# The last chunk of the output weights ahead of the last low columns, and another order of the routing's tail

## The diff under test

The load of chunk 3 of `w_out` no longer waits for the last low columns of `mixT`; the high half of that chunk is made ahead of the third block's high columns; the low half of chunk 2 is made one step later, between the last two adds to `mixT`. The third block's low columns and the constants of the routing come after the first add to `x`. In the tail, the logits of the last tile are issued ahead of `placed` of the tile before it (whose ranks, like those of the last, now lie in another bank), the low half of the first expert's gate weights comes behind the tables, and the gather buffers are zeroed on ScalarE instead of GpSimd.

```diff
         def RB(t):
-            return pq[:, 0, 128 + t % 2 * NE:128 + (t % 2 + 1) * NE]
+            bank, c = (pq, 128) if t < NT - 2 else (pw, 0)
+            return bank[:, 0, c + t % 2 * NE:c + (t % 2 + 1) * NE]
...
             for t in range(NX2):
                 residual_in(t)
+            weights(N_WO + 3, cols(proj[2], 3 * CW))
             sp.wait_ge(mx_lo, NG)
-            weights(N_WO + 3, cols(proj[2], 3 * CW))
             sp.dma_start(gF[:, :], norm_ffn.to_broadcast([128, D])).then_inc(ld_r, 16)
...
             ranks(NT - 2)
             normed(NT - 1)
+            logits(NT - 1)
             placed(NT - 2)
-            logits(NT - 1)
             ranks(NT - 1)
...
+                            if p == 1 and n == 2:
+                                split_hi(N_WO + 3, 1, 1, lds(N_WO + 3), back=4)
                             high_cols((f_hi, mx_hi)[p], (oT, mixT)[p], n)
                             if p == 0 and n == 1:
                                 gate_rows(1, 0)
-                            if p == 1 and n == 1:
+                            if p == 1 and n == 0:
                                 split_hi(N_WO + 2, 0, 0, lds(N_WO + 2), back=4)
-            split_hi(N_WO + 3, 1, 1, lds(N_WO + 3), back=4)
...
             split_hi(N_MOE + 1, 1, 1, lds(N_MOE + 1))
+            for i in range(NX2):
+                act.wait_ge(st_x[i], st_x0[i] + turn(NT - 1))
+            act.wait_ge(n_h, NT)
+            for x in xg:
+                i_ = copy(x[:, :], C("mcaus")[:, 127:128].to_broadcast([128, D]))
+            i_.then_inc(r_a, 1)
...
                             split_out_lo(c - 2)
+                        if p == 1 and (c, f) == (3, 4):
+                            split_lo(N_WO + 2, 0, 0)
                         if c == 3 and f % 2 == 1:
                             if p == 0:
                                 low_cols(f_hi, NT, oT, n, f_lo)
                             else:
-                                low_cols(mx_hi, 0, mixT, n, mx_lo)
-                                if n == 1:
-                                    split_lo(N_WO + 2, 0, 0)
-
-            ve.wait_ge(mx_lo, NG)
+                                if n < 2:
+                                    low_cols(mx_hi, 0, mixT, n, mx_lo)
+
             io = C("iota")
-            ve.memset(LG[:, :, :], -3e38)
...
+            def routing_constants():
+
+                ve.wait_ge(mx_lo, NG)
+                ve.memset(LG[:, :, :], -3e38)
...
                     ve.tensor_tensor(xc, xc, ZB[q % 2][0:n, 0:CW], ALU.add).then_inc(o_ev, 1)
+                    if q == 0:
+                        low_cols(mx_hi, 0, mixT, 2, mx_lo)
+                        routing_constants()
...
             rank(NT - 2)
-            split_lo(N_MOE, 0, 0)
             best_group(NT - 1)
...
             ve.nop().then_inc(r_v, 1)
+            split_lo(N_MOE, 0, 0)
             split_lo(N_MOE + 1, 1, 1)
...
-                ve.wait_ge(r_a, 1)
+                ve.wait_ge(r_a, 2)
...
-            for i in range(NX2):
-                gp.wait_ge(st_x[i], st_x0[i] + turn(NT - 1))
-            gp.wait_ge(n_h, NT)
-            for x in xg:
-                gp.memset(x[:, :], 0.0)
-            gp.drain()
+            gp.wait_ge(r_a, 1)
```

More of the change, by code:

```diff
@@ L2243, in _ @@
                             else:
-                                low_cols(mx_hi, 0, mixT, n, mx_lo)
-                                if n == 1:
-                                    split_lo(N_WO + 2, 0, 0)
-            ve.wait_ge(mx_lo, NG)
+                                if n < 2:
+                                    low_cols(mx_hi, 0, mixT, n, mx_lo)
             io = C("iota")
-            ve.memset(LG[:, :, :], -3e38)
[L2251 to L2259, removed]
+            def routing_constants():
+                ve.wait_ge(mx_lo, NG)
+                ve.memset(LG[:, :, :], -3e38)
+                ve.memset(LE[:, :, :], 0.0)
+                ve.memset(onesf[:, :], 1.0)
+                ve.memset(Ac[:, 0, :], 0.0)
+                ve.tensor_scalar(thr[:, :], io[:, 0:8], 128.0, 128.0, ALU.mult, ALU.add)
+                ve.memset(big[:, :], float(2 ** 17))
+                ve.tensor_copy(vt[:, 0, :], C("tokid"))
+                ve.scalar_tensor_tensor(out=vt[:, 1, :], in0=C("valid"), scalar=float(T), in1=C("tokid"),
+                                        op0=ALU.mult, op1=ALU.add)
+                ve.drain()
             def bc(a, shape, *at):
```

## The program it belongs to

```
x = x + (sigmoid(g_a) * A + sigmoid(g_b) * B) @ w_out          # 1024 x 1024
hx = _rmsnorm(x, norm_ffn)
g_logits = hx @ w_group + b_group; grp = argmax(g_logits)       # 4 groups
e_logits = hx @ w_router + b_router                             # 4 x 8 experts
top_v, top_i = lax.top_k(in_grp, 2)                             # two experts of the best group
order = argsort(flat_e)                                         # rows by expert
ys = (silu(xs @ w_gate_e[e]) * (xs @ w_up_e[e])) @ w_down_e[e]  # 32 experts
```

## Where the time went without the edit

| what | value |
|---|---|
| time, median of 3 (lowest to highest) | 1825.82 us (1824.31 to 1826.85) |
| profiled execution: time, span | 1827.07 us, 1825.4 us |
| TensorE matmul busy | 1672.5 us (92%) |
| VectorE, ScalarE, GpSimd busy | 885.9 us (49%), 717.4 us (39%), 231.6 us (13%) |
| mean granted TensorE clock | 0.963 |
| TensorE's wait ahead of the third output chunk, for VectorE's add to `x` | 8.16 us |
| TensorE's wait for the first gathered rows | 7.88 us |

### Its profile

The page is one execution under the profiler, slowest core; times in us unless marked ns, Lnnn a source line. Parts: engine busy times, 40 slices in busy tenths (PEclk is TensorE's granted clock), DMA queues, the critical chain, the costliest instruction groups (busy, mean ns, idle before and its releaser), DMA issues.

```text
span 1825.4 us, 31524 instructions
## 1 busy us (share of the span) xinstructions
PE 1672.5 (92%) x12219; PEld 1539.1 (84%) x12220; DVE 885.9 (49%) x1771; ACT 717.4 (39%) x1250; POOL 231.6 (13%) x241
## 2 busy tenths in 40 slices
PE   5999999999999999999999979999799599999980
PEld 4998998989988989888887869999799499999870
DVE  6523224123123111655666632344444699898867
ACT  5433223222232221344444431222211378888762
POOL 3001002001002135000000000000000222334320
PEclk7999999999999999999999989999899699999995
DMA  6023304304114526232222232224322599999987
GB/s 192 24 73 125 96 24 137 107 29 157 59 38 136 166 91 192 72 113 69 69 65 75 85 117 87 86 74 140 108 109 92 183 336 375 372 375 375 361 300 286
DMA packets 141571, 272.46 MB, mean 149 GB/s; under 512 B 36068, under 2 KB 106988, under 8 KB 129132
## 3 DMA queue, kind: packets, MB, share of 16 engines
q1 hardware_dynamic: 105088, 210.70, 33.4%
q0 software_dynamic: 16880, 40.27, 6.2%
q10 hardware_dynamic: 19488, 19.87, 3.3%
HBM read 223.16 MB, written 65.51 MB: 158 GB/s over the span
## 4 chain that ended last, share of the span: by engine, by line
PE 71%; DMA 12%; DVE 8%; ACT 4%; issue 3%; DVEq 1%; ACTq 0%; POOL 0%; SPq 0%; POOLq 0%
PE pb L799 18%; PE pb L801 16%; PE pb L800 16%; DMA stage<-in_w_gate_e 9%; DVE wlo L1801 2%; PE pq L1157 2%; PE pw L1133 2%; PE pq L885 2%; PE pw L902 2%; ACT whi L1367 1%; PE pb L1143 1%; DVE xr L2524 1%; PE pw L799 1%; PE pq L895 1%; PE pw L800 1%
## 5 line engine op out<-in xcount | busy, mean ns | idle before, releaser
L799 PE MATMUL pb<-aTh,wlo 128*128 128x352 f32 x1152 | 385.9, 335 | 18.6 <-DVE aTl L2206 8.4
L801 PE MATMUL pb<-aTh,whi 128*128 128x352 f32 x1152 | 371.9, 323 | 0.0
L800 PE MATMUL pb<-aTl,whi 128*128 128x352 f32 x1152 | 371.9, 323 | 0.0
L799 PE MATMUL pb<-whi,aTl 128*128 128x256 f32 (+1 forms) x1040 | 305.3, 294 | 13.6 <-DVE x L2337 8.2
L800 PE MATMUL pb<-wlo,aTh 128*128 128x256 f32 (+1 forms) x1040 | 295.6, 284 | 0.0
L801 PE MATMUL pb<-whi,aTh 128*128 128x256 f32 (+1 forms) x1040 | 294.2, 283 | 0.0
L799 PEld LDWEIGHTS pb<-aTh,wlo 128*128 128x128 f32 x1152 | 218.1, 189 | 49.7 <-issue 32.8
L1801 DVE TENSOR_TENSOR wlo<-stage,whi 128x2048 fp32r<-128x2048 f32 x72 | 164.6, 2287 | 145.9 <-ACT whi L1367 145.8
L799 PEld LDWEIGHTS pb<-whi,aTl 128*128 128x128 f32 (+1 forms) x1040 | 196.6, 189 | 29.8 <-DVE x L2337 8.4
L800 PEld LDWEIGHTS pb<-aTl,whi 128*128 128x128 f32 x1152 | 218.8, 190 | 0.0
L801 PEld LDWEIGHTS pb<-aTh,whi 128*128 128x128 f32 x1152 | 218.2, 189 | 0.0
(11 more groups left out here) (406 smaller groups left out, 2916.1 us busy)
## 6 DMA issues: line engine op xcount, KB each, us to landing
stg<-in_w_down_e SPq DMA_DIRECT2D x32, 1024.0 KB, 14.5
stage<-in_w_in SPq DMA_DIRECT2D x30, 1024.0 KB, 5.6
stage<-in_w_gate_e SPq DMA_DIRECT2D x16, 1024.0 KB, 15.1
stage<-in_w_up_e SPq DMA_DIRECT2D x16, 1024.0 KB, 15.0
stg<-in_w_gate_e SPq DMA_DIRECT2D x16, 1024.0 KB, 15.2
stg<-in_w_up_e SPq DMA_DIRECT2D x16, 1024.0 KB, 14.9
zg_scratch<-go ACTq DMA_DIRECT2D x48, 176.0 KB, 1.9
sgt<-zg_scratch SPq DMA_DIRECT2D x16, 528.0 KB, 3.5
```

What stands on the lines that cost most here:

```text
L799: pe.matmul(out, ll, rh, start=first, stop=False)
L800: pe.matmul(out, lh, rl, start=False, stop=False)
L801: return pe.matmul(out, lh, rh, start=False, stop=last)
```

## Forecast, written ahead of the run

Where the output projection begins, the chain of waits through the last weight chunk's load, ScalarE's high half and VectorE's low half binds, not TensorE; about 9 + 2.4 = 11.3 us gained gives 1814.5 us, range 1811 to 1819.5.

## On the chip

Change in run time: -0.69%.

The changed kernel takes 1815.14 us (median of 5, 1811.94 to 1817.10) beside 1826.85 us before (median of 5); the ratio is 0.9931, 95% interval 0.9918 to 0.9945, or about 12.6 us less (0.0069 x 1826.85; the interval is 10.0 to 15.0 us, and the two medians differ by 11.7 us). One of the five executions of the kernel before took 3895.78 us, the other four 1824.31 to 1828.73 us, and the ratio is taken without it. The profiled execution took 1817.10 us, with a span of 1815.7 us and a mean granted clock of 0.966.

The account below looks back on a forecast made before the run.

Parts of the forecast that it names:

- The low half of the last chunk: VectorE's part of the last output weight chunk: ends near 1289.7 us instead of 1299.45, 9.7 us earlier.
- The second add: Second add to x on VectorE, behind the low columns (3.16 us) and constants (0.8 us): ends near 1294.5 us.
- the fourth chunk's matmuls: Last output chunk on TensorE, 2.8 us of matmuls at full clock: ends near 1297.5 us.
- Later tiles: Tiles after the first: every one is TensorE-bound and keeps the first tile's gain of 8 to 9.7 us.
- the feared case of a stream that does not move: Expert weights' stream stays, low clock lasts into the second tile, norm's loads late: about 1830 us; chance of slower 0.02.
- The gain in the front: Gain up to the first tile's transposes, kept by later tiles: about 9 us, between 8 and 9.7.
- the lower end, 8 us: Smallest gain at the first tile's transposes, by the clock granted: they start at 1306.5 us instead of 1314.2.
- the upper end: Largest gain at the first tile's transposes, 9.7 us: they start at 1304.5 us instead of 1314.2.
- the loads of the norm and the router: Issued from 1293.3 us behind the low columns, last lands 9.8 us later, near 1303; first norm ends at 1304.5.
- the earliest time forecast: TensorE reaches the first tile's transposes at 1304.5 us at the earliest, at 1306.5 at the latest.
- The tail: Logits end at 1434.1 us rather than 1436.5, 2.4 us less, limited by the transposes and their copy.
- two things that stood ahead of the logits' first use: In the tail: a 2.21 us instruction overlapping GpSimd's memsets (twin 0.22 us) and a 2.28 us low half, both to go.

## Looking back

### Why the prediction was right, and which term was too small

**The outcome and its main cause.** The change made the kernel faster, 1815.14 us where 1814.5 us was forecast. That the two lie 0.6 us apart is partly luck: the forecast started from 1825.82 us, the kernel before measured 1826.85 us beside the change, and the gain was larger than forecast. The main cause is that the last chunk of the output weights is loaded ahead of the last low columns and no longer behind them, so that its low half is ready some 6 to 10 us earlier and TensorE's wait of 8.16 us, for an add that queues behind it, shrinks to 0.90 us with the load alone and 1.55 us with the whole change. With this load alone moved ahead, and all else as before, the kernel took 1817.10 us beside 1827.64 us (ratio 0.9946), and the stretch from the last branch projection to the last add to `x`, called the front here, fell from 145.58 to 136.71 us; with the whole change it fell to 135.01 us.

**Where these 10.57 us come from.** Up to the first tile's transposes TensorE needed 33.12 us before (1280.95 to 1314.07 us), 24.27 us with the load alone moved and 22.50 us with the whole change. Its waits in that stretch came to 3.25 + 8.16 = 11.41 us before, 3.25 + 0.90 = 4.15 us with the load alone, and 1.04 + 1.55 + 1.34 + 0.30 = 4.23 us with the whole change. So the load takes away all of the waiting that goes, 7.3 us. The remaining 3.4 us are the same 144 matmuls of the output projection and the gaps between them in less time: 21.71 us before, 20.12 us with the load alone, 18.27 us with the whole change. That is mostly the clock. After its wait of 8.16 us TensorE was granted half the clock (0.50 from 1300 to 1305 us, that is 1.2 GHz), and after the wait of 3.25 us a mean of 0.66 from 1285 to 1290 us (0.50 in the run with the load alone moved); after the changed kernel's waits, none above 1.55 us, it stayed at 1.00 (2.4 GHz). The new order of the splits leaves as much waiting as the load alone does (4.23 and 4.15 us); it has short waits in place of the one of 3.25 us ahead of the projection, and its 1.7 us come by the clock. That the clock by itself lengthens the stretch was shown by giving TensorE spare matmuls in the two waits of the kernel before, whose results nothing reads: VectorE's wait stayed, the clock stayed at 1.00, and the front fell by 2.7 us. The Trainium skill, "TensorE: Matmul & The Clock Gate", section "What's actually happening", says that TensorE's clock is gated to half when it has been idle and released by activity; the trace agrees, with 0.50 behind the wait of 8.16 us and 1.00 behind those of 1.55 us and less.

**The steps that held.** The low half of the last chunk was forecast to end 9.7 us earlier; measured from the last branch projection it ended 8.55 us after it instead of 18.50 us, 9.95 us earlier. The second add was forecast near 1294.5 us and the end of the fourth chunk's matmuls near 1297.5 us; less the 3.1 us by which this profile runs late from before the change, they came at 1294.3 and 1297.5 us. Later tiles kept the gain (10.62 us at the first tile's transposes, 10.57 us at the last add), and the expert weights' stream moved along with the gather: from the tables to the end the kernels need 380.8 and 381.2 us, so the feared case of a stream that does not move did not come.

**The term that was too small.** The gain in the front was put at about 9 us, between 8 and 9.7 by the clock; it measured 10.57 us in this profile and 11.1 us (145.58 - 134.47) when the part of the change ahead of the tail was made alone. Two steps made it too small. First, the lower end, 8 us, allowed for a low clock; it never fell in the changed stretch (granted clock 1.00 from 1280 to 1310 us of the changed profile). Second, the upper end rested on the loads of the norm and the router, which were forecast to land 9.8 us after they are first issued, as they had before, where the last of them went out 5.9 us after the first; now it went out 3.5 us after it (1296.06 to 1299.54 us), the first went out 0.4 us sooner than forecast, and VectorE was released by the last one 9.2 us after the first issue (1296.06 to 1305.24 us). With the front part alone that took 7.5 us (1292.64 to 1300.13 us), and TensorE did not wait for the norm at all. In the changed kernel the norm waited for a load, 2.81 us on VectorE, as forecast, but it held TensorE for 0.30 us only, and the transposes came about 1 us sooner than the earliest time forecast (1306.58 - 3.13 us for 1304.5 us).

**The tail.** The tail is the stretch from the last add to `x` to the last instruction of the tables. Forecast 2.4 us less, measured 2.65 us: from the last add to `x`, the logits of the last tile were first used after 9.98 us before and 7.33 us after. With the tail alone changed, the kernel gained the same 2.66 us there, in a stretch of 15.40 us for 18.06 us, and its ratio was 0.9982 (0.9969 to 0.9994). The forecast had the new order limited by the last tile's transposes and their copy, and it is: VectorE waits 1.56 us for the logits, and TensorE's logits follow that copy.

It also named two things that stood ahead of the logits' first use: a small instruction of VectorE that took 2.21 us beside GpSimd's memsets, and the 2.28 us low half. When the gather buffers were zeroed on GpSimd again and all else left as changed, that instruction took 2.21 us for 0.24 us as it had before, and the tail grew by 0.31 us only: with the logits ahead of `placed`, most of the held instruction lies in their shadow. But that the rest of the 2.65 us belongs to the order is not shown by it. In the kernel before, `placed` and the logits ran right behind the instruction that follows the held one:

```profile
1433.78 0.48 DVE L2311 TENSOR_SCALAR OR<-cst,rk 128x128 f32<-128x128 f32 x2
1434.32 1.06 PE L1241 MATMUL pq<-OB,OR 128*128 128x32 f32 x4 [2.20 <-DVE OR L2311]
1435.31 1.17 PE L1225 MATMUL pq<-wr,h2T 128*32 128x36 f32 x16
```

The low half ran beside them from 1434.18 us and ended with the logits (1436.46 and 1436.48 us), so there it was the held instruction that delayed the logits and not the low half. By these rows the zeroing on ScalarE alone, in the old order, would have brought about 2 us (an estimate, 2.21 - 0.24). No run made that change, nor one with the logits ahead of `placed` alone, so how the 2.65 us divide between the two is open. The Trainium skill, "SBUF — State Buffer", section "SBUF: two separate sides", says that VectorE and GpSimd share a pair of ports which one instruction holds to its end; the trace agrees in that the held instruction ends 0.05 us after the memsets, and it was held through both of them.

**The sum.** Front and tail give 13.2 us by the profiles, the timed ratio about 12.6 us (10.0 to 15.0), the medians 11.7 us, the forecast 11.3 us; of the 1.9 us that the forecast lacked in the traces, 1.6 (10.57 - 9) were missing in the front.

### What to carry to other kernels

When a load waits on a semaphore, ask which buffer it needs and wait for that alone: here the buffer was free 14.9 us before the load was issued (1275.20 to 1290.10 us), because a later, unrelated wait stood ahead of it in the queue. Count the waits of TensorE one by one and not only in sum: with 4.15 us of waiting, 3.25 of them in one piece, the way to the first transposes took 1.8 us longer than with 4.23 us in pieces of 1.55 us or less. Where a profile's start differs by chance by more than a part of a change is worth, measure stretches from an event of their own, as was done here for parts of 0.3 to 2.7 us.

### What the runs showed of the hardware that was not expected

The low clock did not only follow the wait, it outlasted it. In the kernel before, TensorE went back to work at 1299.84 us, and between 1300 and 1305 us it was at 0.50 with 24 matmuls in 5 us, where 45 went through at 1.00 with the spare matmuls. With the load of the last chunk alone moved, TensorE lost the clock after the same first wait of 3.25 us, but worked on from 1285.50 us until 1294 us, and there the clock came back: 0.50 from 1285 to 1290 us, 0.85 in the next 5 us, 1.00 after that, in spite of a wait of 0.90 us at 1295.02 us.

An instruction of VectorE on 128x32 elements, 0.24 us by itself, shows as 2.21 us busy while two memsets of GpSimd run beside it. The profile counts the time in which it is held as busy, so such a wait is in no list of waits; the duration of its twins gives it away.
